# Retention's value and gate projections of two tiles by seven block products, with one rotation projection in every step

**Trace summary.** One profiled execution on the slowest core, in us unless ns is written; L12 is line 12 of the kernel. 1 busy time (PEld: TensorE's weight loads), 2 busy tenths in 40 slices (PEclk: granted clock), 3 DMA queues, 4 the chain that ended last, 5 costly groups with the idle time before them and its releaser, 6 DMA issues.

```text
span 1703.3 us, 28840 instructions; the slowest of 8 cores (1701.9 to 1703.3 us)
## 1 busy us (share of the span) xinstructions
PE 1655.6 (97%) x8380; PEld 778.1 (46%) x8380; DVE 1146.4 (67%) x2061; ACT 615.1 (36%) x1101; POOL 709.8 (42%) x860
## 2 busy tenths in 40 slices
PE   5898999999999999999999999999999999999998
PEld 2444455544444444444444444444444444444443
DVE  4655667576786787676666666666776757768658
ACT  4356777321433424322222222223342133333333
POOL 3313576500040040367677677777882002304002
PEclk9999999999999999999999999999999999999999
DMA  8722012132313323432224214115023123221304
GB/s 234 120 46 41 14 24 50 33 62 37 50 32 63 47 35 63 70 54 43 41 40 76 41 32 84 30 33 85 19 42 54 25 50 51 38 50 26 63 1 198
DMA packets 67285, 93.51 MB, mean 55 GB/s; under 512 B 46400, under 2 KB 46656, under 8 KB 67136
## 3 DMA queue, kind: packets, MB, share of 16 engines
q0 software_dynamic: 16704, 60.82, 21.8%
q1 hardware_dynamic: 50144, 30.76, 7.3%
q10 hardware_dynamic: 288, 0.10, 0.0%
HBM read 133.60 MB, written 8.39 MB: 83 GB/s over the span
## 4 chain that ended last, share of the span: by engine, by line
PE 91%; DVE 4%; issue 2%; ACT 1%; DMA 1%; POOL 1%; DVEq 0%; SPq 0%; POOLq 0%; ACTq 0%
PE pm L950 48%; PE pm L960 28%; PE pm L1171 9%; PE pm L1232 1%; PE pm L1237 1%; PE pm L955 1%; DVE h L1432 1%; PE pm L1228 1%; DMA h<-x 1%; DVE hnT L1464 0%; PE pm L1219 0%; DVE arena L1771 0%; ACT junk L1275 0%; DVE arena L1502 0%; DVE arena L1452 0%
## 5 line engine op out<-in xcount | busy, mean ns | idle before, releaser
L1432 DVE TENSOR_TENSOR h<-pm,h 128x512 f32<-128x512 f32 x416 | 282.1, 688 | 139.9 <-PE pm L950 125.0
L950 PE MATMUL pm<-hnT,wring 128*128 128x512 bf16 (+1 forms) x1408 | 325.1, 385 | 10.7 <-DVE hnT L1464 7.8
L950 PE MATMUL pm<-wring,arena 128*128 128x512 bf16 (+1 forms) x1408 | 330.0, 380 | 0.0
L1787 POOL DMA_DIRECT2D wring<-wtiles x116 | 64.7, 564 | 577.2 <-PE pm L960 411.6
L950 PE MATMUL pm<-wring,hnT 128*128 128x512 bf16 x1280 | 301.7, 381 | 0.0
L960 PE MATMUL pm<-hnT,wring 128*128 128x512 f16 x960 | 235.7, 379 | 2.6 <-DVE arena L1571 1.1
L950 PEld LDWEIGHTS pm<-hnT,wring 128*128 128x128 bf16 (+1 forms) x1408 | 137.6, 99 | 175.1 <-issue 20.2
L950 PEld LDWEIGHTS pm<-wring,arena 128*128 128x128 bf16 (+1 forms) x1408 | 136.8, 98 | 161.2 <-issue 0.5
L950 PEld LDWEIGHTS pm<-wring,hnT 128*128 128x128 bf16 x1280 | 122.4, 98 | 133.8 <-issue 1.6
L1634 DVE TENSOR_TENSOR pm<-pm,arena 128x512 f32<-128x512 f32 x80 | 55.9, 699 | 138.5 <-PE pm L960 138.5
L960 PEld LDWEIGHTS pm<-hnT,wring 128*128 128x128 f16 x960 | 93.2, 98 | 118.0 <-issue 7.6
(11 more groups left out here) (165 smaller groups left out, 2366.2 us busy)
## 6 DMA issues: line engine op xcount, KB each, us to landing
wring<-wtiles POOLq DMA_DIRECT2D x116, 512.0 KB, 7.2
h<-x SPq DMA_DIRECT2D x16, 512.0 KB, 9.0
out<-arena SPq DMA_DIRECT2D x16, 512.0 KB, 2.7
arena<-arena SPq DMA_TRANSPOSE x80, 2.4
xn<-positions SPq DMA_DIRECT2D x4, 256.0 KB, 4.0
arena<-ret_norm_w SPq DMA_DIRECT2D x4, 256.0 KB, 7.4
wring<-norm_final_w SPq DMA_DIRECT2D x1, 512.0 KB, 11.1
smask<-c_smask SPq DMA_DIRECT2D x1, 256.0 KB, 13.2
```

Of the source, the lines that this page charges most:

```text
L950: mm = eng.matmul(out, lhsT=lhs[i], rhs=rhs[i], start=i == 0, stop=i == n - 1)
L1432: bk.release(eng.tensor_tensor(out=hs, in0=bk.of(*use)[:, :], in1=hs, op=ALU.add), *use)
L1787: w_in[slot(tag)].mark(eng.dma_start(out=to, in_=dr["wtiles"][issued]), by=16)
```

**Starting point.**

- median of 3 runs: 1706.77 us (1706.74 to 1725.96)
- the profiled execution: 1705.09 us, span 1703.3 us
- granted TensorE clock, all cores: 0.994 to 0.995
- PE busy: 1655.6 us (97%), 8380 matmuls
- DVE busy: 1146.4 us (67%)
- ACT busy: 615.1 us (36%)
- POOL busy: 709.8 us (42%)
- chain that ended last: PE 91%, DVE 4%, issue 2%
- window 900.00 to 916.42 us (two steps of the retention): PE 16.42, DVE 10.65, ACT 3.94, POOL 12.63

**Task.**

```python
proj = rmsnorm(h, norm_mix_w[1]) @ odd_w_in[0]       # q 1024, k 1024, v 2048, g 2048
# for each head and chunk n of 128 tokens, q and k rotated by position:
scores = (q_n @ k_n.T) * d_mat
o = scores @ v_n + (q_n * q_decay) @ state
state = chunk_decay * state + (k_n * k_decay).T @ v_n
y = (o - mean(o)) * rsqrt(var(o) + EPS) * ret_norm_w * silu(g)
h = h + concat_heads(y) @ odd_w_out[0]               # 2048 -> 1024
```

**Change tried.** Tiles 0 and 1 of each head keep their direct products. Each later pair of tiles gets V and gate from a 2x2 block form: two token tiles by (V, gate) columns, with the 1024 channels in two halves. Seven products r1 to r7 of 4 matmuls each stand for the eight of 4 matmuls (32 matmuls become 28). They need sums of token blocks ("rsum", four for each pair, on GpSimd), sums of weight blocks ("rweight", four for each head, on VectorE, while tiles 0 and 1 run) and additions of partial results: ScalarE copies r1 into a second bank and r5 into SBUF, VectorE adds r5 to r6 and to r7. r1, r5, r2, r6 and r3 stand in the even step, r7 and r4 in the odd one; so with mix, output and rotary the even step has 41 matmuls beside the scores and the odd one 29, where each had 37.

Further: the retention's activations and weights are f16; the rotary of a step is that of r = n + 4 where it was n + 6, and stands before both halves of the output projection; qT and kT have two buffers where they had three; the ring gives two slots to weight sums; the scaling of the state goes from GpSimd to ScalarE ("ret_state"); the norm weights are multiplied once for each head into the rows of the output weights on ScalarE ("ro_scale") and no longer into each gate; V and gate banks are fixed (0, 1, 5), and everything else but the mix's output rotates over banks 3, 4, 6, 7.

```diff
+    nr = NS - 2
...
@@ -543,20 +553,41 @@
 
     def before_retention(t):
         yield from np1.step()
-        if 8 <= t < 14:
-            yield from rotary(t - 14)
+        if 8 <= t < 12:
+            yield from rotary(t - 8)
+
+    def paired(n):
+        return n < NT and n % T >= 2
+
+    def token_pair(n, which):
+
+        if paired(n):
+            for k in which:
+                yield ("rsum", n, k)
 
     yield ("ffn", 0)
     yield from ffn(0, npf, before_retention, begun=(0,))
     yield ("retention",)
     for n in range(NT + 3):
-        if n >= NT - T + 4:
+        hh, t = n // T, n % T
+        if n >= NT - T + 4 and n % 2 == 0:
             yield from npg.step()
         if 1 <= n <= NT:
             yield ("ret_mix", n - 1)
+        if n < NT and not paired(n):
+            yield ("ret_v", n)
+        elif n < NT and n % 2 == 0:
+            yield ("r1", n)
+            yield ("r5", n)
+            yield ("r2", n)
+        elif n < NT:
+            yield ("r7", n - 1)
+        if n >= NT - T + 4 and n % 2 == 1:
+            yield from npg.step()
         if n < NT:
-            yield ("ret_v", n)
             yield ("ret_qk", n)
+        if 1 <= n <= NT and t != 0:
+            yield ("ret_state", n - 1)
         if np1.n < T + 3:
             yield from np1.step()
         if n == NT + 1:
@@ -564,20 +595,35 @@
                 yield from gate_up(1, npg, 0, 0, 0, ci, 0, begin=True)
         if 1 <= n <= NT:
             yield ("ret_norm", n - 1)
-            yield ("ret_turn", n - 1)
+        if n < NT and not paired(n):
+            yield ("ret_g", n)
+            yield from ((("rweight", hh, 0), ("rweight", hh, 1)) if t == 0 else (("rweight", hh, 2), ("rweight", hh, 3)))
+        elif n < NT and n % 2 == 0:
+            yield ("r6", n)
+        if n % 2 == 0:
+            yield from token_pair(n + 2, (0, 1))
+        else:
+            yield from token_pair(n + 1, (2,))
         if n < NT:
-            yield ("ret_g", n)
-            if n % T == T - 1 and n < NT - 1:
-                yield ("used", [(nm, n // T, i) for nm in ("rv", "rg") for i in range(2)])
+            yield from rotary(n + 4)
+        if n % 2 == 1 and paired(n):
+            yield ("r4", n - 1)
         if n >= 3:
             yield ("ret_out", n - 3, 0)
-        if n == NT + 1:
-            yield ("used", [(nm, NR // NG - 1, i) for nm in ("rv", "rg") for i in range(2)])
-        yield from rotary(n)
-        if n >= 3:
             yield ("ret_out", n - 3, 1)
             if (n - 3) % T == T - 1:
                 yield ("used", [("ro", (n - 3) // T, i) for i in range(2)])
+        if paired(n) and n % 2 == 0:
+            yield ("r3", n)
+            if t == T - 2:
+                yield ("used", [("rv", hh, i) for i in range(2)])
+        elif paired(n) and t == T - 1:
+            yield ("used", [("rg", hh, i) for i in range(2)])
+        if n % 2 == 0:
+            yield from token_pair(n + 2, (3,))
+        if n < NT and t == 2:
+            for i in range(2):
+                yield ("ro_scale", hh, i)
...
-    qT = [AR.b(2 * GS).rearrange("p (a s) -> p a s", a=2) for _ in range(3)]
-    kT = [AR.b(2 * GS).rearrange("p (a s) -> p a s", a=2) for _ in range(3)]
-    rnw = [AR.f(512), rnw_odd]
+    qT = [AR.b(2 * GS).rearrange("p (a s) -> p a s", a=2) for _ in range(2)]
+    kT = [AR.b(2 * GS).rearrange("p (a s) -> p a s", a=2) for _ in range(2)]
+    rsum = [AR.b(512) for _ in range(3)] + rsum
+    rsum = [x.bitcast(PROD).rearrange("p (k c) -> p k c", k=HALF) for x in rsum]
...
-            return (0, 1, 5)[(rot["ret"] - 1) % 3]
+            return (3, 4, 6, 7)[(rot["ret"] - 1) % 4]
 
...
                 hh, t = n // T, n % T
                 nm = "rv" if s[0] == "ret_v" else "rg"
-                p = bk.take(pe, bank_ret(), s[0], n)
+                p = bk.take(pe, {("ret_v", 0): 0, ("ret_g", 0): 1, ("ret_v", 1): 5, ("ret_g", 1): 0}[s[0], t], s[0], n)
                 pe.wait_ge(*bk.freed("flip", RT, t))
                 for i in range(2):
                     pe.wait_ge(*w_at((nm, hh, i)))
                     w_done[(nm, hh, i)] = (s[0], n)
-                project(p[:, :], hn_rows(t), [w_half((nm, hh, k // 4))[:, k % 4, :] for k in range(KD)], (s[0], n))
+                project(p[:, :], hn_rows(t, hn_of(0)), [ret_half(nm, hh, k // 4)[:, k % 4, :] for k in range(KD)], (s[0], n))
+            elif s[0] in ("r1", "r2", "r3", "r4", "r5", "r6", "r7"):
+                n = s[1]
...
+                hh = n // T
+                b11, b21, b12, b22, t1, t2, t4 = ret_pieces(hh)
+                p = bk.take(pe, {"r1": 0, "r2": 0, "r5": 5, "r3": 5}.get(s[0], 1), *s)
+                if s[0] == "r1":
+                    pe.wait_ge(*bk.freed("flip", RT, n % T + 1))
+                    lhs, rhs = ret_tokens(n, 0), b11
+                elif s[0] == "r2":
+                    pe.wait_ge(*bk.freed("r1", n))
+                    lhs, rhs = ret_tokens(n, 1), b21
+                    w_done[("rv", hh, 0)] = w_done[("rv", hh, 1)] = s
+                elif s[0] == "r3":
+                    pe.wait_ge(*bk.freed("r6", n))
+                    pe.wait_ge(rsum_ok, rsum_ok.at(n, 3))
+                    lhs, rhs = rsum[3], b22
+                elif s[0] == "r4":
+                    pe.wait_ge(*bk.freed("r7", n))
+                    pe.wait_ge(rweight_ok, rweight_ok.at(hh, 2))
+                    lhs, rhs = ret_tokens(n + 1, 1), t4
+                elif s[0] == "r5":
+                    pe.wait_ge(rsum_ok, rsum_ok.at(n, 0))
+                    pe.wait_ge(rweight_ok, rweight_ok.at(hh, 0))
+                    lhs, rhs = rsum[0], t1
+                elif s[0] == "r6":
+                    pe.wait_ge(*bk.freed("r1", n))
+                    pe.wait_ge(rsum_ok, rsum_ok.at(n, 1))
+                    pe.wait_ge(rweight_ok, rweight_ok.at(hh, 1))
+                    lhs, rhs = rsum[1], t2
+                else:
+                    pe.wait_ge(*bk.freed("r6", n))
+                    pe.wait_ge(rsum_ok, rsum_ok.at(n, 2))
+                    pe.wait_ge(rweight_ok, rweight_ok.at(hh, 3))
+                    lhs, rhs = rsum[2], b12
+                    w_done[("rg", hh, 0)] = w_done[("rg", hh, 1)] = w_done["ret sums"] = s
+                seven(p[:, :], lhs, rhs, s[0] in ("r1", "r5"), s)
             elif s[0] == "ret_qk":
                 n = s[1]
                 G_, tsl = n // TPG, slice((n % TPG) * 128, (n % TPG + 1) * 128)
-                q_, k_ = qT[G_ % 3], kT[G_ % 3]
-                ps = bk.take(pe, 7, "ret_qk", n)
+                q_, k_ = qT[G_ % 2], kT[G_ % 2]
+                ps = bk.take(pe, bank_ret(), "ret_qk", n)
...
                     for a in range(2):
...
                 G_, tsl = n // TPG, slice((n % TPG) * 128, (n % TPG + 1) * 128)
                 po = bk.take(pe, 2, "r_o", n)
-                pe.wait_ge(*bk.freed("ret_v", n))
...
+            elif s[0] == "r1":
+                n = s[1]
+                act.wait_ge(*bk.filled(*s))
+                act.wait_ge(*(bk.freed("r4", n - 2) if n % T > 2 else bk.freed("ret_g", n - 2)))
+                bk.release(eng.activation(out=bk.ps[1][:, :], in_=bk.of(*s)[:, :], func=AF.Copy, scale=1.0), *s)
+            elif s[0] == "r5":
+                n = s[1]
+                act.wait_ge(*bk.filled(*s))
+                act.wait_ge(*junk_last)
+                bk.release(eng.activation(out=p5r, in_=bk.of(*s)[:, :], func=AF.Copy, scale=1.0), *s)
+                junk_last = bk.freed("r7", n)
+            elif s[0] == "r2":
+                n = s[1]
+                act.wait_ge(*bk.filled(*s))
+                bk.release(eng.activation(out=V_sb[n % 2], in_=bk.of(*s)[:, :], func=AF.Copy, scale=1.0), *s)
+            elif s[0] == "r4":
+                n = s[1]
+                act.wait_ge(*bk.filled(*s))
+                bk.release(eng.activation(out=V_sb[(n + 1) % 2], in_=bk.of(*s)[:, :], func=AF.Copy, scale=1.0), *s)
+            elif s[0] == "r3":
+                n = s[1]
+                act.wait_ge(*bk.filled(*s))
+                act.wait_ge(ys_ok, ys_ok.at(n - 2))
+                bk.release(eng.activation(out=gsb[n % 2], in_=bk.of(*s)[:, :], func=AF.Silu, scale=1.0), *s)
+            elif s[0] == "r7":
+                n = s[1]
+                act.wait_ge(*bk.freed(*s))
+                gs_ok.mark(eng.activation(out=gsb[(n + 1) % 2], in_=gsb[(n + 1) % 2], func=AF.Silu, scale=1.0), n + 1)
+            elif s[0] == "ret_state":
+                n = s[1]
...
+                act.wait_ge(*bk.freed("r_kv", n, 1))
+                stb_ok.mark(eng.activation(out=stb[n % 2], in_=Ur[:, :, :], func=AF.Copy, scale=gC), n)
+            elif s[0] == "ro_scale":
+                _, hh, i = s
+                act.wait_ge(rnw_in, 16)
...
+            elif s[0] == "r6":
+                dve.wait_ge(*bk.filled(*s))
+                dve.wait_ge(*bk.freed("r5", s[1]))
+                bk.release(eng.tensor_tensor(out=bk.ps[5][:, :], in0=bk.of(*s)[:, :], in1=p5r, op=ALU.add), *s)
```

(114 more changed lines are left out.)

47 lines of the change are left out of this document (19 added, 28 removed).

**Estimate beforehand.** TensorE was taken to bound the retention, with most of the saving lost to other engines' chain in odd steps: 1706.8 - 24 + 20 + 5 + 3 - 5 = about 1706 us, 8 times in 10 between 1691 and 1719.

**Outcome.** The kernel now needs 2.6% more time.

The changed kernel took 1761.82 us (median of 4 runs, 1739.73 to 1762.47), the kernel before 1706.76; the ratio is 1.026, with an interval of 1.019 to 1.033. The forecast was 1706 us. In three of the four runs some cores had a granted clock of 0.976 to 0.980 and spans of 1754 to 1761 us, while those at 0.993 to 0.995 had 1733 to 1738 in every run, so what follows, the experiments too, goes by runs without such cores: here 1739.7 us against 1706.2 to 1706.8, 33 us or 1.9%.

What follows compares the result with a forecast made beforehand.

Steps and rivals of the forecast that it cites:

- What the change saves: In the retention, 28 pairs of tiles lose 4 matmuls each at 0.216 us apiece: 24 us in all.
- The chain of the odd step: VectorE and ScalarE work ending near 7.2 us outlasts 6.5 us of matmuls; 0.7 us lost per pair, about 20 us.
- The wait for rotation sums: Next step's scores wait for GpSimd's sums after a rotary group's last projection: perhaps 0.3 us in 16 steps, 5 us.
- the term of 3 us for weight sums, the late load at a head's start and the norms in the last head: These three extras at head starts and in the last head may together cost 3 us.
- The return of 5 us from less queueing on ScalarE: ScalarE operations would queue less than the forecast counted, giving back 5 us.
- The strongest way to slower, 1720 us: GpSimd's rotation sums end after the next scores in every group and head, over 1 us each, beside full ScalarE wait.

**Why the prediction was wrong.**

The main cause of the outcome: the change takes 24.2 us of matmuls away and brings 60 us of waits into TensorE's queue. About half of them, 30 us, lie in odd steps, because eight matmuls fewer there (29 for 37) make the step shorter than the chain on VectorE and ScalarE that it must wait for. With both rotation projections of a pair of steps (the rotated query and key projections, 8 matmuls each) moved into the odd step, and nothing else, the kernel took 1718.9 us in the place of 1739.7, and a pair of steps 15.73 us in the place of 16.53 (16.42 before the change). With the gate's silu put last in ScalarE's queue, behind the copy of V, it took 1722, with the state's scaling back on GpSimd 1725.

- What the change saves was right. 112 matmuls of 0.216 us are 24 us, and where hardly anything waits a pair is shorter: 15.73 us.
- The chain of the odd step was right in its parts and its length. The forecast said that the statistics start 0.85 us into the step and take 2.60 us with the state update, that the addition to the gate's last product (r7) makes V's last product (r4) start at about 4.2, and that silu, scaling, normalisation and V's copy end near 7.2. The trace of the changed kernel has the statistics at 0.98, r4 at 4.35, the end of V's copy at 7.02 and the next mix at 7.28. That its total of 20 us meets the 20.1 measured in the odd steps of tiles 3 to 15 is partly luck: 28 steps at 0.7 us were forecast, and 22 lost 0.79 to 1.38 each; the other six, in the last head, lost 10 us more.
- The wait for rotation sums was right in kind and half its size. 0.3 us in 16 steps, 5 us, was said; it came in 15 steps, about 0.67 us or more in each, 11.3 us. All even steps also lose 0.18 us because the second product for V (r2) waits for ScalarE's copy of the first (r1), which the forecast left out: 3.2 us from tile 4 on in heads 0 to 2.
- The step that failed is the term of 3 us for weight sums, the late load at a head's start and the norms in the last head. It measured about 18 us: 4.5 in tiles 0 to 2 of the heads beside the rotation sums, and 13.1 in the last head from tile 4. There the odd step's chain has a square of 1.05 us and a read-out of 0.19 more on ScalarE and 1.22 us of VectorE's transposed copy, so 7.28 becomes 8.2 to 8.6; where no rotation projection is left, the step needs 5.6 us and takes 8.3. With direct products in that head the stretch from step 49 to 63 went from 131.5 to 120.8 us though it had 28 matmuls more. What the 4.5 us of tiles 0 to 2 are made of was not tried.
- Another 6.3 us behind the last mix stood in no term: a wait of 3.38 us for the last normalisation, and 3.0 us of a lower clock behind it on the slowest core. The wait follows from the place of the rotation projections and not from the products. With four of them ahead of the retention for six, the first gate product of the next block takes the PSUM bank of the last mix's output; with direct products in the last head the wait is there too (4.24 us), and in both runs with five ahead, where that product takes another bank, it waited for other data, 1.88 and 1.80 us, and 39.6 and 40.1 us passed there for 42.6. No run changed the bank alone.
- The return of 5 us from less queueing on ScalarE did not come: its four operations stood end to end, as counted.
- The sum with the measured terms is 1706.8 - 24.2 + 59.6 = 1742.2 for 1739.7 measured; the two profiled executions, 1705.1 and 1739.7 us, differ by 34.6, and the count from steps gives 35.4. The strongest way to slower, 1720 us, had the right kind of cause, and too little of it, as it took the last head for a small thing. The chance of slower by over 2% was put at 0.02; by the run of 1739.7 us the kernel is 1.9% slower, and the measured ratio is 1.026 (1.019 to 1.033), so whether it is over 2% is not settled.

**What to carry to other kernels.**

When matmuls are taken out of a bound queue, compare each step, not the pair or the stage, with the longest chain of the other engines inside that step, from the release that starts it to the one that the next step needs: 29 matmuls (6.5 us) against a chain of 7.28 lost all that 28 matmuls for 32 had saved, while 37 and 33 kept most of it (15.73 us a pair for 16.42). Take the stretches where another stage overlaps one by one, with their added operations in that chain: twelve steps beside the next norms lost 15.4 us, the 22 odd steps before them 20.1. In an in-order queue put what is read late (here silu of the gate) behind what is read first: this move cost no work and gave back 17 us. And where a change alters how often a ring of banks is taken, look which bank the next stage starts with.

**What the runs showed of the hardware.**

- The granted clock fell behind single waits of TensorE, but not on every core. In the changed kernel one core waited 3.38 us behind the last mix and then needed 11.59 us for 40 matmuls (8.63 before the change), with 0.95 in 1280 to 1345 us; another waited 3.38 us too and kept 1.00. Where the wait was 1.88 us the clock stayed at 1.00.
- With both rotation projections in the odd step, one core waited 3.8 us for weights once, had a granted clock of 0.91 in 860 to 900 us and of 0.95 in 1270 to 1340, and took 1717.1 us; another waited 1.9 us there, had 1.00 in both, and took 1707.4.
- One group of 4 matmuls did not cover a copy of PSUM between two groups that depend on it: r1, then r5 with 0.86 us of matmuls, then r2, and r2 waited 0.18 us for ScalarE's copy of r1, whose instruction takes 0.58 us, in every even step.
- GpSimd was busier by 43 us in 300 with the state's scaling back on it, and the kernel was 15 us faster: when its small operations came mattered, and not its load.
